# Expert weights in a ring of three sets instead of two, with the expert blocks written out

## The diff under test

The ring gets a third set, chunks 12 to 17. It lies over memory that the front used: `xres` (the residual tiles), `yT`, `vg`, `p`, `ya` and `ptail` are moved into `big`'s third part; `h2T`, `wst`, `bw` and `ag` into one tile `done_early`, whose row 0 the overflow plan uses later. Three experts (29, 30, 31) come first, in fixed order. Four chunks of expert 31 are loaded during the front, each when two more tiles of `xres` are stored (`load_over_x`), chunks 16 and 17 after it. SyncE's loads of `spread`, `tabs` and the store of the gates go to ScalarE's queue. All expert blocks are written out on every engine, without loops. Blocks by rows are 9 of 96, 13 of 80 and 10 of 64 (before 8, 14 and 10).

```
+SETS = 3
+FIRST = NE - SETS
+SORTED_CAPS = (96,) * 6 + (80,) * 13 + (64,) * 10
+TURNS = [at for big in range(FIRST // 2) for at in (big, FIRST - 1 - big)] + [FIRST // 2]
+CAPS = [CAP] * SETS + [SORTED_CAPS[at] for at in TURNS]
...
-        xres = sb("xres", [P, NT, D])
-        big = sb("big", [P, 2 * CH * CHW])
+        big = sb("big", [P, SETS * CH * CHW])
...
+        own = 2 * CH * CHW
+        xres = big[:, own:own + NT * D].rearrange("p (j d) -> p j d", d=D)
+        yT = big[:, own + NT * D:own + (NT + 1) * D].rearrange("p (k n) -> p k n", n=P)
...
+            def load_over_x(i):
+                sp.wait_ge(x2_stored, 16 * i)
+                n = 2 * CH + i // 2 - 1
+                sp.dma_start(chunk_dst(n, n % CH), chunk_src(FIRST + n // CH, n % CH)).then_inc(chunk_in[n], 16)
+
+            for i in range(LAST - 1):
                 store_h2(i)
+                if i % 2 == 1:
+                    load_over_x(i + 1)
...
-            for s in range(2):
-                sp.wait_ge(rows_in[s], 16)
+            sp.wait_ge(rows_in[0], 16)
             sp.wait_ge(out_b, NT)
             for n in range(CH, 10):
                 load_chunk(FIRST + 1, n)
+            sp.wait_ge(x2_stored, 16 * NT)
+            load_chunk(FIRST + 2, 16)
+            sp.wait_ge(v_ready, NT)
+            sp.wait_ge(yaT_done, NT)
+            sp.wait_ge(ptail_ready, NT)
+            load_chunk(FIRST + 2, 17)
             sp.wait_ge(order_ready, 1)
-            with sp.Fori(1, NE // 2) as h:
-                load_weights(h)
+            for b in range(SETS, NE):
+                at = TURNS[b - SETS]
+                turn = sp.value_load(order[0:1, at:at + 1], min_val=0, max_val=NE - 1)
+                for c in range(CH):
+                    sp.wait_ge(used, CH * (b - SETS) + c + 1)
+                    load_chunk(turn, CH * (b % SETS) + c)
...
+            act.wait_ge(table_late, 16 * 2)
+            for w in range(WAYS):
+                act.dma_start(spread[w:P:WAYS, :, :].rearrange("p e c -> p (e c)"),
...
-            pairs(pe, block_pair)
+            for b, m in enumerate(CAPS):
+                run_block(b, m)
```

More of the change, by code:

```diff
@@ L58, in in_halves @@
     return m <= NS
+HALVES = [sum(in_halves(m) for m in CAPS[:b + 1]) for b in range(NE)]
 def reached(eng, sem, n):
@@ L279, in build @@
         xq_made = sem("xq_made")
-        chunk_in = [sem(f"chunk_in{c}") for c in range(2 * CH)]
+        chunk_in = [sem(f"chunk_in{c}") for c in range(SETS * CH)]
         used = sem("used")
@@ L441, in _ @@
             store_h2(LAST - 1)
+            load_over_x(LAST)
             sp.wait_ge(p_copied, NT)
@@ L994, in _ @@
             dve.tensor_scalar(order, key_int[:, 0, :], NE - 1, None, ALU.bitwise_and).then_inc(order_ready, 1)
-            own, end, one = blk[:, 0, :], blk[:, 1, :], blk[:, 2, :]
+            owned, end, one = blk[:, 0, :], blk[:, 1, :], blk[:, 2, :]
             begin, ahead = blk[:, 3, :], key_row[:, 2, :]
@@ L1015, in plan_overflow @@
                                                thresholds.unsqueeze(1).to_broadcast([1, NE, OVER]), ALU.is_gt),
-                     lambda: dve.tensor_reduce(own, over_k, AX, ALU.add),
+                     lambda: dve.tensor_reduce(owned, over_k, AX, ALU.add),
                      lambda: dve.memset(one, 1.0),
-                     lambda: dve.tensor_tensor_scan(end, one, own, 0.0, ALU.mult, ALU.add),
+                     lambda: dve.tensor_tensor_scan(end, one, owned, 0.0, ALU.mult, ALU.add),
                      lambda: dve.tensor_tensor(cmp, by_n(end), numbers.unsqueeze(2).to_broadcast([1, MAXO, NE]),
@@ new lines, in run_block @@
+            def run_block(b, m):
+                h, s = b // 2, b % 2
+                turn_of, first_chunk = 16 * (b // SETS) + 16, CH * (b % SETS)
+                pe.wait_ge(xgT_ready, b + 1)
+                if b > 0:
+                    pe.wait_ge(hhT_ready, b)
+                for part, out in enumerate((up1, up3)):
+                    for half in range(2):
+                        n = first_chunk + 2 * part + half
+                        pe.wait_ge(chunk_in[n], turn_of)
+                        for k in range(4):
+                            for j in range(KF):
+                                for c in range(SPLIT):
+                                    w = P // SPLIT
+                                    last = pe.matmul(out[c * w:(c + 1) * w, j, 0:m],
+                                                     up_weights(n)[:, k, j * P + c * w:j * P + (c + 1) * w],
+                                                     xT[:, 4 * half + k, 0:m], start=(half + k + j == 0),
+                                                     stop=(half + k == 4), skip_group_check=True)
+                        last.then_inc(used, 1)
+                        if b == 0 and part + half == 0:
+                            pe.wait_ge(onehot_ready, 1)
+                            pe.matmul(ps[0:1, 4, 0:NE], key_own[0:FIRST, 0:1], oh[0][0:FIRST, :], start=True,
+                                      stop=True).then_inc(keys_done, 1)
+                if b + 1 < NE:
+                    pe.wait_ge(rows_in[1 - s], 16 * h + (32 if s else 16))
+                    turn(xg[1 - s], P, xgT_done)
+                if b > 0:
+                    pe.wait_ge(y_ready, b)
+                    if in_halves(CAPS[b - 1]):
+                        pe.wait_ge(y_half_ready, HALVES[b - 1])
+                pe.wait_ge(hhT_ready, b + 1)
+                for half in range(2):
+                    n = first_chunk + 4 + half
+                    pe.wait_ge(chunk_in[n], turn_of)
+                    for k in range(2):
+                        for cols in range(2):
+                            first = NS * cols if in_halves(m) else 0
+                            last = pe.matmul(ps[first:first + m, 5 + cols, :], hhT[:, 2 * half + k, 0:m],
+                                             down_weights(n)[:, k, cols * 512:(cols + 1) * 512],
+                                             start=(half + k == 0), stop=(half + k == 2), skip_group_check=True)
+                    last.then_inc(used, 1)
```

233 lines of the change are left out of this document (82 added, 151 removed).

## The program it belongs to

```
def hier_route(x2d, ...):            # top 1 of 4 groups, then top 2 of its 8 experts
    ...
    return eidx, gates
def expert_block(args):
    xb, e = args
    h = jax.nn.silu(xb @ w1[e]) * (xb @ w3[e])
    return h @ w2[e]
...
x = x + moe_ffn(h2, eidx, gates, exp_w1, exp_w3, exp_w2)
```

## The kernel as it stood

| | us |
|---|---|
| median of 3 runs | 987.46 (986.7 to 987.93) |
| the profiled execution, its own time | 985.68 |
| its span, first to last instruction | 983.5 |
| expert stage on TensorE | 401.9 to 947.5 |
| TensorE busy over the span | 901.1 (92%) |
| mean granted TensorE clock | 0.969 |

### One profiled run, no edit

The page is one execution under the profiler, slowest core; times in us unless marked ns, Lnnn a source line. Parts: engine busy times, 40 slices in busy tenths (PEclk is TensorE's granted clock), DMA queues, the critical chain, the costliest instruction groups (busy, mean ns, idle before and its releaser), DMA issues. The chain is left out here.

```text
span 983.5 us, 24999 instructions
## 1 busy us (share of the span) xinstructions
PE 901.1 (92%) x10538; PEld 590.9 (60%) x10538; DVE 257.3 (26%) x772; ACT 109.9 (11%) x173; POOL 154.2 (16%) x235
## 2 busy tenths in 40 slices
PE   5999999999999994899999999998899899999950
PEld 2545545454554562867786778665757667686630
DVE  1444453634545266240101011010010100001006
ACT  0210210101111012000010000000000010010104
POOL 1000100000000001212231313221312213122110
PEclk9999999999999997799999999999999999999985
DMA  9770110101001026599999999999999999999938
GB/s 346 287 271 1 44 43 0 43 0 43 21 21 43 3 68 265 195 403 400 393 393 402 400 400 393 404 391 411 394 406 407 396 405 391 407 401 395 402 97 330
DMA packets 57412, 258.45 MB, mean 263 GB/s; under 512 B 10808, under 2 KB 11888, under 8 KB 40340
## 3 DMA queue, kind: packets, MB, share of 16 engines
q1 hardware_dynamic: 47932, 238.58, 60.0%
q0 software_dynamic: 9248, 19.30, 7.9%
q10 hardware_dynamic: 192, 0.00, 0.0%
HBM read 240.86 MB, written 24.98 MB: 270 GB/s over the span
## 5 line engine op out<-in xcount | busy, mean ns | idle before, releaser
L1251 PEld LDWEIGHTS ps<-hT,big 128*64 128x64 f32 x8192 | 294.0, 138 | 45.0 <-issue 29.1
L1251 PE MATMUL ps<-hT,big 128*64 128x80 f32 (+2 forms) x8192 | 305.0, 234 | 14.3 <-DMA big<-in_exp_w 7.2
L1272 PE MATMUL ps<-big,poolT 128*80 128x512 f32 (+2 forms) x512 | 192.4, 595 | 5.7 <-DMA big<-in_exp_w 4.9
L1148 PE MATMUL ps<-big,hT 128*128 128x512 f32 x384 | 169.8, 602 | 2.4 <-DVE hT L803 1.4
L1272 PEld LDWEIGHTS ps<-big,poolT 128*80 128x80 f32 (+2 forms) x512 | 63.3, 149 | 111.0 <-issue 99.6
L1148 PEld LDWEIGHTS ps<-big,hT 128*128 128x128 f32 x384 | 73.4, 193 | 93.4 <-issue 89.8
L1045 DVE TENSOR_TENSOR poolT<-u,ps 128x320 f32<-128x320 f32 (+2 forms) x32 | 15.5, 484 | 416.9 <-PE ps L1251 416.9
L573 POOL DMA_INDIRECT x_rows<-xn,sidx x32 | 47.2, 1477 | 347.1 <-ACT xn L744 251.5
L550 POOL DMA_INDIRECT slot_table<-ids,dest x18 | 18.8, 1046 | 305.7 <-DVE dest L860 302.6
L1205 PE MATMUL ps<-big,yT 128*128 128x512 f32 x128 | 56.4, 593 | 0.9 <-DVE yT L930 0.9
L1221 PE MATMUL ps<-big,yT 128*128 128x512 f32 x128 | 57.0, 598 | 0.0
(11 more groups left out here) (179 smaller groups left out, 491.8 us busy)
## 6 DMA issues: line engine op xcount, KB each, us to landing
big<-in_exp_w SPq DMA_DIRECT2D x192, 1024.0 KB
big<-in_w_in SPq DMA_DIRECT2D x4, 1536.0 KB, 12.1
big<-in_w_out SPq DMA_DIRECT2D x2, 2048.0 KB, 15.0
x_rows<-xres SPq DMA_DIRECT2D x8, 512.0 KB
h_rows<-xn SPq DMA_DIRECT2D x8, 512.0 KB, 2.7
big<-x_rows SPq DMA_DIRECT2D x8, 512.0 KB, 6.5
out_y_prompt<-big SPq DMA_DIRECT2D x8, 512.0 KB, 3.4
xres<-in_x_prompt SPq DMA_DIRECT2D x1, 3072.0 KB, 11.5
```

The costliest lines, as they stand in the source:

```text
L1148: last = pe.matmul(ps[0:m, bank, :], hT[:, k, 0:m], win[:, k, part * AW:(part + 1) * AW], start=(k == 0), stop=(k == KD - 1))
L1251: last = pe.matmul(out[c * w:(c + 1) * w, j, 0:m], up_weights(n)[:, k, j * P + c * w:j * P + (c + 1) * w], xT[:, 4 * half + k, 0:m], start ...
L1272: last = pe.matmul(ps[first:first + m, 5 + cols, :], hhT[:, 2 * half + k, 0:m], down_weights(n)[:, k, cols * 512:(cols + 1) * 512], start= ...
```

## On the chip

Change in run time: -0.79%.

The changed kernel takes 979.31 us (median of 4 runs, 978.67 to 981.44) where the kernel before took 987.67 us beside it (4 runs, 986.7 to 987.93): ratio 0.9921, 95% interval 0.9904 to 0.9938, 8.4 us less. The forecast was 985.8 us. The profiled execution has a span of 977.4 us and 978.98 us of its own, so 6.7 us less than the profiled one of before.

The account below looks back on a forecast made before the run. In the expert stage TensorE sets the pace in some pairs and waits for weights in others; -19.7 (earlier weights) + 17.5 (late code pages) + 0.5 (moved issues) = -1.7 us, so 985.8 us, range 972 to 995.

Parts of the forecast that it names:

- the first rival: Expert stage: no late pages, idle moments belong to entering or leaving loops; kernel 967.8 us; chance 0.2 for 979 or less.
- A page that holds down matmuls is never late: Expert blocks on TensorE: a code page with down matmuls, 7 us for 16 passes, always arrives in time.
- The stage without waits: 525.9: Expert stage: TensorE's block prices summed without weight waits give 525.9 us, ending at 927.8 instead of 947.45.
- Sum 17.5: Up projections of written-out blocks: late code pages cost 9.3 us in 64s, 7.7 in 80s, 0.5 in 96s.
- if the 64s stay at 13.3 the first rival holds: Sign in the changed profile: 64-row blocks still 13.3 us start to start, not near 14.2, would mean no late pages.
- Moved issues: 0.5: Start of the expert stage: loads moved to ScalarE's queue cost between 0 and 4 us, taken as 0.5.
- -19.7: Expert stage: weights loaded earlier end TensorE's waits for them, so the stage ends 19.7 us sooner.
- Last lands near 910: Weight supply of the stage: 180 chunks at 2.86 us, last landing near 910 us, needed by TensorE near 940.
- The lead that should have been 7 chunks at its lowest: Weight ring in the stage: of a lead of 17 chunks, 10 are lost over six 96/64 pairs and four more pairs.
- No late pages: The first rival: written-out blocks cost no page stalls, stage ends near 928, kernel 967.8 us; chance 0.2 for 979 or less.
- Pages dearer: 64- and 80-row up projections: page stalls sum to more than 19.7 us, up to 996.3 us; chance 0.22 for over 989.4.

Follow-up runs that it names:

- experiment 2: The changed kernel without the weight loads of blocks 3 to 31, TensorE's instructions the same: 952.78 us (one run).
- experiment 3: The changed kernel with 15 of the stage's 180 weight loads cut to an eighth of their bytes, every instruction and wait kept: 978.31 us.
- experiment 5: The kernel before, two sets of weights, with TensorE's blocks alone written out and the other engines' loops kept: 997.67 us.
- experiment 6: Two kernels: the changed one with TensorE's weight waits against a register, 981.19 us; the kernel before with each pair's twelfth chunk cut to an eighth, 974.2 us.
- experiment 4: The changed kernel with the four chunks of the front loaded after the gather instead, three sets kept: 987.86 us, ratio 1.0002 to the kernel before.
- experiment 1: The kernel before, with its ring of 12 chunks, with its expert blocks written out on every engine and nothing else changed: 995.65 us, ratio 1.0092.
- 8: The changed kernel with at most five weight chunks under way, 981.16 us, or at most two, 1067.26 us.
- 7: The changed kernel with the second half of each down projection put between the next block's two up projections: 984.23 us.

## Looking back

### Why the prediction was right, and where its sizes were off

**The direction and the mechanism held; the size did not.** The kernel is 8.4 us faster where 1.7 was forecast. Its 979.31 us lies in the range of 972 to 995, but just below the 980 to 989.4 that was the forecast's own, and where the first rival had its chance. That the miss is no larger is luck: two terms were wrong by 12.7 and 7.2 us, with opposite signs. The waits for weights went (1.2 us left), late pages took their place, and their visible sum is 17.5 us, as forecast. They come at whole pages, twenty of the 78, all but one (0.20 us) in the blocks of 64 and 80 rows. Block 31, with quiet queues, has none; block 30 was forecast without one too and has one of 0.40 us, since the queues were full until about 918 us. Experiments 2, 3 and 5 and the packets show the cause: code on TensorE, full queues, not weights. "A page that holds down matmuls is never late" failed once: the page that ends at pass 121 of block 23 holds half a down projection of block 22, with waits for weights in it, and the next one still came 1.27 us late. And of the four idle moments of before, the one in block 23 stood among the transposes, not in a projection.

**"The stage without waits: 525.9" was 12.7 us too long.** From the blocks without an idle moment the changed kernel's own stage is 58.88 (403.30 to 462.18) + 6 x 30.86 + 4 x 29.15 + 8 x 16.96 + 16.9 = 513.2 us. The step that failed is the price of a 64-row block, 13.28 from the earlier trace rows, taken for TensorE's own pace: it held three gaps in its weight loads (experiment 6). Ten such blocks are 10.9 us, the 80s another 2.

**"Sum 17.5" was 6 us too small as a cost, and right as idle time partly by chance.** 537.9 less 513.2 is 24.7 us, 1.2 of it weights, so the late pages go with 23.5: the 17.5 in idle moments, and 6 that no idle moment shows. (From 870.92 to 889.00 is 18.1 us, 1.1 over 16.96, and its idle moment is 0.90.) Most of the 6 is how idle time is counted. A pass starts about 0.2 us before the modelled end of the one before it, and the idle time counts only from that end; pass by pass beside experiment 2, the twenty starts come 21.3 us late. The rest is spread over the passes behind them, with 0.3 us of one more page, in block 17, that came late without an idle row. The latency, mostly 4.9 to 5.7 us, was as said. But with 30 ns a pass instead of 34, 128 passes of 64 rows hide only 3.84 us of it, not 4.35, and a page in a 64 shows 1.2 to 1.5 us of idle time instead of 0.93 (0.47 in the first). Two of the ten 64s escape, those at 610.17 and 766.47, which made the sum fit. The one at 610.17 is one pair after those late at pass 244 and 193: its page would end at pass 142 to 144, so it began at 14 to 16, just behind a down projection, and the packet with the code behind it began at 608.92, 1.8 us before that page's own first pass. That TensorE's list is read ahead during the slow down passes would explain it; that is inferred, not tested. The quicker blocks wait longer for their code: one error feeds the other, with the sign turned. And the sign "if the 64s stay at 13.3 the first rival holds" would have misled: the ten take 13.5 us on average, late pages and all, from a base of 12.19.

**"Moved issues: 0.5" was 1.4 us.** The stage began at 403.30 instead of 401.94. The wait for the first gather, which ends the front, began 0.3 us earlier than before and was 5.9 us instead of 4.3, since the gather itself went out at 392.73 instead of 391.86; why, no run shows. Block 1's rows were in time as forecast: their transposes ran at 416.89, straight behind the up projections.

Together: -19.7 - 12.7 + 24.7 + 1.4 = -6.3 us, where the profiled executions differ by 6.7.

**"Last lands near 910" was too early.** The DMA engines of the changed kernel are full until about 918 us and the last weights land at about 932. The lead that should have been 7 chunks at its lowest was gone at 777 us. The term cost nothing, because what counts is whether TensorE waits, and it hardly did. But the margin was some 3 us by the estimate of experiment 4, not 20.

**The rivals.** No late pages (967.8 us) fell: it needs quiet queues (experiment 2). Pages dearer was right in its direction, 23.5 us in place of 17.5, and did not decide, because the stage beneath was shorter. The Trainium skill's "Runtime: NRT & Kernel Launch", section "Instruction fetch mechanics", says that the cost of crossing from one block of code to the next is mostly hidden. The trace of experiment 2 agrees, with no idle moment in its up projections. With full queues the runs decide otherwise: twenty crossings show 17.5 us of idle time, and written-out code alone costs 9 us (experiment 1).

No version beats the changed kernel with all its work: 981.2 twice (experiments 6 and 8) and 984.2 (7) are the nearest.

### What to carry to other kernels

When the DMA engines run full, code is one more thing that they bring: ask for each stretch of 128 short passes whether it lasts as long as a page's latency, and keep in a loop what fits. Before more buffers are given to a stage, work out both limits, the supply's and the engine's own with its late code; here they lay some 3 us apart by that estimate, and taking either one away alone gave 1 us or a loss. Take an engine's own pace from its quickest block, not from a typical one under load.

### What the runs showed of the hardware

- Under full queues the next page of code (16 KB, 128 f32 passes) was there 4.9 to 5.7 us after the one before began in 17 of 20 cases, whether a chunk of 1 MB lands 24.4 or 14.4 us after its issue; with 64 rows TensorE runs through one in 3.84 us. The transfer itself took 1.1 us with full queues and with quiet ones (the page at 553.93); it began 2.7 us after the page before in the one case and 0.1 us after it in the other.
- A block of 64 rows took 13.28 us in the loops of the kernel before and 12.19 us in the same loops with most of a twelfth of the weights cut. In written-out code under full weights it took 12.19 too. What makes its three gaps is open.
- A full-width f32 pass with 64 rows takes 112.5 ns, two half-width ones 60.
- Two chunks of 1 MB in flight do not keep the DMA engines busy (1067 us); five do (981 us).
